# Expert gathers of a decoder step: one semaphore for each group of four slots in place of one for each slot

## What was changed

The sixteen semaphores `loaded`, one for each slot, become four, one for each group of four slots. A wait for a slot's data is made once a group, for all four gathers (64 counts). GpSimd waits once a group, for the consumption of the group's fourth slot, and then issues the four gathers one after another. The counter `zero`, which nothing reads, counts groups. Bytes, gathers, dots, diagonals and matmuls stay as they are.

```diff
     NSLOT = TOPK
+    GRP = 4
+    NQ = NSLOT // GRP
...
-    loaded = [k.sem(f"ex_slot_loaded{n}") for n in range(NSLOT)]
+    loaded = [k.sem(f"ex_rows_loaded{q}") for q in range(NQ)]
...
                     for n in range(NSLOT):
-                        pool.wait_ge(p["vdone"], (i * PH + h) * NSLOT + n + 1)
-                        pool.sem_inc(p["zero"], 1)
+                        if n % GRP == 0:
+                            pool.wait_ge(p["vdone"], (i * PH + h) * NSLOT + n + GRP)
+                            pool.sem_inc(p["zero"], 1)
                         pool.indirect_dma_start(out=UV[n][:, :], out_offset=None, in_=uv_dram,
-                                                in_offset=bass.IndirectOffsetOnAxis(ap=idx[b][:, n:n + 1], axis=0)).then_inc(loaded[n], 16)
+                                                in_offset=bass.IndirectOffsetOnAxis(ap=idx[b][:, n:n + 1], axis=0)).then_inc(loaded[n // GRP], 16)
...
                         for n in range(NSLOT):
-                            pe.wait_ge(loaded[n], (i * PH + h) * 16 + 16)
+                            if n % GRP == 0:
+                                pe.wait_ge(loaded[n // GRP], (i * PH + h) * (16 * GRP) + 16 * GRP)
                             pe.wait_ge(p["diag"], (i * PH + h) * NSLOT + n + 1)
...
                         for n in range(c * SUB, (c + 1) * SUB):
-                            dve.wait_ge(loaded[n], (i * PH + h) * 16 + 16)
+                            if n % GRP == 0:
+                                dve.wait_ge(loaded[n // GRP], (i * PH + h) * (16 * GRP) + 16 * GRP)
```

## The program it belongs to

```python
def peer_ffn(h, w_q, k1, k2, u, v):
    ...                                    # e: expert of (token, head, k); gate: its softmax weight
    def one_block(args):                   # blocks of 128 tokens
        hb, eb, gb = args
        a = jax.nn.gelu(jnp.einsum('td,thkd->thk', hb, u[eb], preferred_element_type=jnp.float32))
        return jnp.einsum('thk,thkd->td', (gb * a).astype(v.dtype), v[eb])
    ...
```

## Where the time went without the edit

| | |
|---|---|
| median of 3 runs | 5981.87 us (5981.66 to 5982.26) |
| profiled execution, its own time | 5981.66 us |
| its span in the profile | 5979.5 us |
| TensorE busy | 4675.8 us (78%) |
| VectorE busy | 2635.0 us (44%) |
| GpSimd busy | 1229.7 us (21%) |
| accumulating matmuls, line 1569 | 2011.2 us busy, x4096 |
| dots, line 1655 | 1250.0 us busy, x1024 |
| gathers, line 1527 | 1192.0 us busy, x1024 |
| DMA queue of the gathers | 1083.11 MB, 43.7% of 16 engines' span |

### One profiled run, no edit

The page is one execution under the profiler, slowest core; times in us unless marked ns, Lnnn a source line. Parts: engine busy times, 40 slices in busy tenths (PEclk is TensorE's granted clock), DMA queues, the critical chain, the costliest instruction groups (busy, mean ns, idle before and its releaser), DMA issues. The chain is left out here.

```text
span 5979.5 us, 42076 instructions
## 1 busy us (share of the span) xinstructions
PE 4675.8 (78%) x11996; PEld 2190.3 (37%) x12036; DVE 2635.0 (44%) x5885; ACT 918.4 (15%) x1968; POOL 1229.7 (21%) x1104
## 2 busy tenths in 40 slices
PE   6999999996767767687774787777688777777687
PEld 1444444443445444333331233333233333333233
DVE  2000000002343344389997555555555555555554
ACT  1000000002222221121110111111111111111111
POOL 0000000000000000000001543444444444444443
PEclk8999999996777776798886898988888888889888
DMA  7143434263010004411002999999999999999998
GB/s 251 51 146 129 150 130 141 100 228 136 32 53 30 35 33 151 157 46 41 34 20 118 382 422 382 422 386 422 387 422 422 386 422 387 422 387 422 386 422 334
DMA packets 246731, 1409.19 MB, mean 236 GB/s; under 512 B 23291, under 2 KB 75171, under 8 KB 109796
## 3 DMA queue, kind: packets, MB, share of 16 engines
q0 software_dynamic: 148896, 1083.11, 43.7%
q1 hardware_dynamic: 72118, 272.53, 13.0%
q10 hardware_dynamic: 25664, 52.88, 2.3%
HBM read 1341.66 MB, written 159.08 MB: 251 GB/s over the span
## 5 line engine op out<-in xcount | busy, mean ns | idle before, releaser
L1569 PE MATMUL ex_acc<-ex_UV,ex_diag 128*128 128x512 f32 x4096 | 2011.2, 654 | 463.8 <-ACT ex_diag L1594 463.8
L1655 DVE CUSTOM_DVE_ANT_0 ex_UV<-ex_UV,ex_h 128x1024 f32<-128x1024 f32 x1024 | 1250.0, 1225 | 1056.7 <-DMA ex_UV<-in_peer_uv,ex_idx 994.2
L1527 POOL DMA_INDIRECT ex_UV<-in_peer_uv,ex_idx x1024 | 1192.0, 1164 | 1463.1 <-PE ex_acc L1569 1179.4
L1569 PEld LDWEIGHTS ex_acc<-ex_UV,ex_diag 128*128 128x128 f32 x4096 | 853.9, 211 | 1620.4 <-issue 1044.4
L390 PE MATMUL z_ps<-win,hT 128*128 128x464 f32 x3024 | 1189.2, 555 | 16.0 <-ACT z_stage L372 10.9
L390 PEld LDWEIGHTS z_ps<-win,hT 128*128 128x128 f32 x3024 | 539.5, 180 | 665.0 <-issue 649.2
L720 DVE TENSOR_SCALAR mx_xb<-mx_O,mx_ab 128x128 f32<-128x128 f32 x32 | 9.0, 344 | 1236.2 <-PE mx_O L533 1236.2
L1516 POOL DMA_INDIRECT ex_UV<-in_peer_uv,ex_idxT x8 | 7.6, 952 | 1869.0 <-DVE ex_idxT L1623 1866.9
L1589 ACT ACTIVATE ex_u<-ex_u 128x8 f32<-128x8 f32 x128 | 26.7, 208 | 2066.4 <-DVE ex_u L1442 2066.4
L1594 ACT ACTIVATE ex_diag<-misc,ex_w 128x128 f32<-128x128 f32 x1024 | 313.3, 388 | 146.1 <-DVE ex_w L1667 146.1
L466 POOL DMA_DIRECT2D mx_masks<-table_masks x1 | 0.7, 708 | 1365.9 <-POOLq L139 1365.9
(11 more groups left out here) (331 smaller groups left out, 3516.6 us busy)
## 6 DMA issues: line engine op xcount, KB each, us to landing
out_kv_w_sample<-in_cache_kv_w SPq DMA_DIRECT2D x8, 8188.0 KB, 41.7
win<-in_w_in SPq DMA_DIRECT2D x21, 1856.0 KB, 10.1
z_scratch<-z_stage ACTq DMA_DIRECT2D x21, 1856.0 KB
ada<-in_ada_w SPq DMA_DIRECT2D x12, 2048.0 KB, 8.1
ex_UV<-in_peer_uv,ex_idx POOLq DMA_INDIRECT x1024, 16.8
out_kv_w_sample<-in_cache_kv_w SPq DMA_DIRECT2D x8, 2044.0 KB, 16.8
mx_zg<-z_scratch SPq DMA_DIRECT2D x8, 1544.0 KB, 7.2
mx_zq<-z_scratch SPq DMA_DIRECT2D x8, 1536.0 KB, 10.1
```

Source lines behind the costliest of these rows:

```text
L1527: pool.indirect_dma_start(out=UV[n][:, :], out_offset=None, in_=uv_dram, in_offset=bass.IndirectOffsetOnAxis(ap=idx[b][:, n:n + 1], axis=0 ...
L1569: last = nc.tensor.matmul(acc[:, b, :], dg[:, n, :], V[n][:, b * 512:(b + 1) * 512], start=False, stop=False)
L1655: nc.vector.tensor_tensor_reduce(out=U[n], in0=U[n], in1=h2[:, :], scale=1.0, scalar=0.0, op0=ALU.mult, op1=ALU.add, accum_out=a[:, n:n + ...
```

## Timing with the edit

Change in run time: +2.8%.

| | before | after |
|---|---|---|
| median | 5981.87 us | 6147.45 us (6146.60 to 6150.02) |
| ratio | | 1.0277 (95% interval 1.0260 to 1.0295) |
| profiled execution | 5981.66 us | 6135.23 us |
| its span | 5979.5 us | 6133.5 us |

The kernel became slower by 165.6 us, 2.8%. The forecast was 6056 us with a range up to 6095 us: the direction was right, the size less than half.

A forecast was written before the change was run, and what follows sets the result against it. DMA transfers were taken to bound the expert stage. Losses of 55 us at seven boundaries, 4 us at the end and 15 us between boundaries sum to 74 us, so 6056 us; range 6028 to 6095 us.

The forecast's parts named there:

- No removed wait ends the path: Whole kernel: the change removes semaphore waits on GpSimd, TensorE and VectorE, none of which ends the path.
- A tile boundary loses 9.3 us and gets 1.5 us back, 7.8 us net, 55 us for seven: At seven token-tile boundaries: dots delayed 3.6 us, first gather 5.75 us; a fuller queue and unshared output store return 1.5 us.
- The two delays: At a boundary: three dots, about 3.6 us, move behind the last landing; a group's first gather starts 5.75 us later.
- a fuller restart gives some back: At a boundary: about 1.5 us comes back, as the queue restarts fuller and the output store no longer shares it.
- The first refill comes 17.2 us after the last landing between boundaries: Between boundaries: 13.6 us before plus 3.6 us gives 17.2 us, while the other half is used up after 19.9 us.
- An extra 3.6 us, once, for the dots behind the last landing at the end: End of the last head: the three dots moved behind the last landing cost 3.6 us more.
- About 0.3 us lost in each head between boundaries, 15 us in all: Some 56 heads: a gather on an empty queue lands after 5.5 us where 5.2 us would be in time.
- The 5.5 us: Between boundaries: the time a gather that finds the queue empty takes to land.
- The range, up to 6095 us: Whole kernel: 6028 to 6095 us, with chances 0.02 faster, 0.05 the same, 0.93 slower.

## Afterwards

### Why the prediction was right on the direction and wrong on the size

The main cause of the measured outcome: refills that come too late for the gather queue. A head gathers sixteen slots in two halves of eight, and a half's slots are refilled while the other half's transfers keep the queue busy. With the change a half's first gather was issued on average 17.3 us (15.3 to 18.6) after the last landing of that half, before the change 8.2 us (third to seventh heads of each tile). From its first gather to the landing of all eight slots then took 24.4 us.

These two parts add up to the time of a head in every kernel, so the sum alone proves nothing. Moving the sixteen slots of a head at 422 GB/s takes 39.8 us. While the refill comes early enough, a later one is made up for by a shorter wait in the queue: 8.2 and 31.6 us before, 14.1 and 25.7 us with the refills alone grouped. With a refill after 17.3 us the eight slots would have had to land within 22.5 us. They took 24.4 us, and 23.0 us at best, so the loop over dots, weights, matmuls and refill sets the period, 41.7 us, in place of the transfers.

A kernel that only delayed the refills by as much, with no shared semaphore and no delayed dot, took 6166.60 us, against 6147.45 us for the change and 5981.41 us for the kernel before beside it. That is what shows lateness as sufficient. Grouping the refills alone (6010.13 us) and grouping the data waits alone (6003.80 us) left the heads between boundaries at 39.8 us on average.

TensorE's granted clock does not explain the difference. In the stretch at 4490 to 4505 us TensorE had been idle for 5.7 us; its granted clock was 0.53 (nearly all at 1.2 GHz) from 4495.5 to 4499 us, when the matmuls of a half had begun, and 1.00 (2.4 GHz) from 4499.5 us on. Over the matmuls of a half's first four slots it averaged 0.79 with the change and 0.82 before, but also 0.77 and 0.78 in the two kernels with one part alone, whose heads lost nothing between boundaries. It is a part of the 17.3 us all the same: with the change these matmuls took 9.0 us, and 7.1 us in the two of 80 halves with the full clock throughout. Without these 1.9 us the head would be back at 39.8 us, an estimate from these rows that no run tested.

Point by point:

- *No removed wait ends the path.* Nothing contradicts it: no run with fewer waits gained anything, and with groups of two the kernel was still slower, 5997.03 us.
- *A tile boundary loses 9.3 us and gets 1.5 us back, 7.8 us net, 55 us for seven.* Right in sum: 8.4 us each, 58.7 us. The two delays appeared separately too: 3.4 us where only the dots waited for four slots, 3.8 us where only the refill did. That the latter is less than the 5.75 us of the prediction fits its idea that a fuller restart gives some back, but no run measured that part, and no row stood behind the 1.5 us.
- *The first refill comes 17.2 us after the last landing between boundaries.* Right: 17.3 us on average.
- *An extra 3.6 us, once, for the dots behind the last landing at the end.* Right: from the last landing to the end of the kernel passed 34.6 us instead of 31.2, 3.4 us more. In steady running, too, the GELU begins 4.8 us after a landing instead of 1.4.
- *About 0.3 us lost in each head between boundaries, 15 us in all.* This step failed (56 heads at 0.3 us would be nearer 17 us, which changes little). Heads in the middle of a tile lost 1.8 us each, 86.9 us in all; with the last heads of the tiles (16.7 us) it is 103.6 us. The mechanism was right, that a refill comes just too late for the queue; the term that was mis-sized is the landing of the gathers behind an empty queue. The prediction let the first land after 5.5 us and, in effect, every further slot 2.48 us later, as on a full queue: 5.5 + 7 x 2.48 = 22.9 us for eight slots. They took 24.4 us on average. In the first halves of the heads the first gather landed after 6.1 us on average (5.4 at best), the second 3.1 us behind it, the third 2.6 us, and the rest at full rate. With 17.3 + 24.4 = 41.7 us instead of 17.2 + 22.9 = 40.1 us the estimate would have been 1.9 us a head. The 5.5 us was the shortest landing in the trace of the kernel before, of one gather at 3299.2 us in the first head of the first tile; from 3360 us on none landed there in less than 6.7 us. One best case stood for the mean of many, in a difference of two large terms where 1.5 us is five times the result.
- *The range, up to 6095 us.* It allowed about 0.7 us more per head than the estimate, though the whole term was known to rest on a slack of tenths of a microsecond.

In the stretch at 4506 us the trace shows where 1.5 us went: the rate fell to 234 and 265 GB/s in two slices of 1.05 us and then stayed at 367 to 406 GB/s for seven more, with gathers already queued. The DMA engines were not idle in these seven: from 4509 to 4515 us their busy share was 1.00 at 386 GB/s, where from 4484 to 4504 us it was 1.01 at 423 GB/s. So the same busy time moved fewer bytes. Why the rate returns so slowly is open; no run isolated it. The Trainium skill, page "DMA: Bandwidth & Descriptors", section "Anatomy of one DMA — SWDGE (gpsimd) path", fits a DMA as 2.0 us plus its bytes at 436 GB/s, a fixed cost made up mostly of the write receipt. By it eight slots of 1.05 MB, with the fixed cost paid once, would take 2.0 + 8 x 2.4 = 21.2 us, an estimate; the trace's 24.4 us decides, and the fit would have made the error larger.

The same page, section "Why a DMA increments its semaphore by 16 and not by 1", says that only the full count tells that the data has landed, and that an intermediate value does not tell which. No run here waits for less than the full count. With one semaphore for four gathers the dots of this kernel wait for the count of all four, and after the last group of a half landed the GELU began 4.8 us later, where it was 1.4 us before.

### What to carry to other kernels

Where buffers are refilled in a ring and the DMA engines look saturated, add up the whole loop of one buffer (last landing to refill, then refill to landing on a queue that has just run dry) and compare it with the time in which the queue serves all buffers. Here 39.8 us were allowed; a refill after 14.1 us still fitted, and one after 17.3 us, with 24.4 us to the landing, did not. Two delays that are each free between the boundaries can cost there together, so grouping should be tried on the wait for data or on the refill before it is put on both. And when the slack left is a small difference, take the restart of a drained queue from a mean of whole rounds, not from the shortest landing of one transfer.

### What the hardware showed that was not expected

A queue that nearly ran dry cost more than the gap itself. In the stretch shown, after two slices of 1.05 us at 234 and 265 GB/s the engines moved 367 to 406 GB/s for some 7 us before they were back at about 422, so that a dip of 0.9 us became a loss of 1.5 us, and in most of that time they counted as fully busy (share 1.00). Four gathers, or one, counting on a semaphore made no measurable difference to the transfers as long as the queue stayed filled: 39.78 and 39.77 us a head.
